# The first gate/up step of each feed-forward block as eight plain block products, with the token block differences made behind it

### What is the reference?

```python
def rms_norm(x, g):
    xf = x.astype(jnp.float32)
    y = xf * lax.rsqrt(jnp.mean(xf * xf, axis=-1, keepdims=True) + NORM_EPS)
    return (y * g.astype(jnp.float32)).astype(x.dtype)

def swiglu(h, w_gate_up, w_down):            # D_MODEL = 1024, D_FF = 2816
    gu = h @ w_gate_up
    return (jax.nn.silu(gu[..., :D_FF]) * gu[..., D_FF:]) @ w_down

for layer in range(DEPTH):                   # DEPTH = 2
    ...                                      # the mixer, x += mixer(rmsnorm(x))
    xp = xp + swiglu(rms_norm(xp, norm_ffn[layer]), w_gate_up[layer], w_down[layer])
    xs = xs + swiglu(rms_norm(xs, norm_ffn[layer]), w_gate_up[layer], w_down[layer])
```

### Which lines change?

The first step of each layer's gate/up part no longer uses the seven products. TensorE takes eight plain block products per group, a slice of 128 rows at a time over four banks, directly with the scaled tokens and the raw weight blocks. The weight sums of that step, the additions that combine its results, and the copies for them are gone. The token block differences (`operand_difference`) are still made, as steps 1 to 10 use them: three per row of the first half before the step, the others during it. The first step's four gate weight remainders are made by GpSimd, the four of up by VectorE. Step 1 is taken out of the loop, as it has waits of its own for the differences. The last block's norm total is asked of TensorE after the second slice of the first group, rather than after the fourth product. The memory places of the scaled tokens change with it. The diff, cut to its core:

```diff
...
+            low("lower", 3)
             late(TAIL + 2)
             add(TAIL + 3)
-            operand_second(dve, f, 0, 0)
-            low(1, 3)
-            operand_second(dve, f, 0, 1)
-            low(2, 0)
-            weight_low(2)
-            operand_second(dve, f, 0, 2)
-            low(2, 1)
-            operand_second(dve, f, 0, 3)
-            low(2, 2)
+            differences("E1")
+            differences("T1")
             late(TAIL + 3)
             add(TAIL + 4)
-            weight_low(3)
-            low(2, 3)
-            low(3, 0)
-            low(3, 1)
-            weight_low(4)
             add(TAIL + 5)
-            low(3, 2)
-            low(3, 3)
+            differences("T2")
 
...
+            for k in range(4):
+                plain_low(pool, f, "G", k)
...
+        def plain_source(k):
+            m, kh = PLAIN[k]
+            return rawg[m][:, 512 * kh:512 * kh + 512]
+
+        def plain_high(act, f, kind, k):
+
+            raw_ready(act, f, kind, 0)
+            c = PLAIN_SLOT[kind][k]
+            if kind == "G":
+                act.wait_ge(w_used, BEFORE[layer_of(f)] + (2, 2, 3, 3)[c] + 1)
+            elif k < 3:
+                act.wait_ge(w_used, BEFORE[layer_of(f)] + KT)
+            else:
+                f["gu_ps"].wait(act, 10)
+            act.activation(Rh[c][:, :], plain_source(k), ACT.Copy).then_inc(f["w_high"].sem, 1)
+
+        def plain_low(eng, f, kind, k):
+            c = PLAIN_SLOT[kind][k]
+            f["w_high"].wait(eng, 4 * KINDS[kind] + k + 1)
+            eng.tensor_tensor(Rl[c][:, :], plain_source(k), Rh[c][:, :].bitcast(F32), ALU.subtract).then_inc(f["low_pool"].sem, 1)
 
...
-        def operand_second(dve, f, h, j):
-
-            f["x_sum"].wait(dve, MADE[h] + 12)
-            f["x_lo"].wait(dve, BEGUN[h] + 4 + j + 1)
-            dve.tensor_tensor(quarter(h, j, 0), quarter(h, j, 3), quarter(h, j, 0), ALU.subtract).then_inc(f["x_sum"].sem, 1)
-
-        def operand_ends(dve, f, h, k):
-
-            j = ENDS[h][k]
-            dve.tensor_tensor(quarter(h, j, 1), quarter(h, j, 3), quarter(h, j, 1), ALU.subtract).then_inc(f["x_sum"].sem, 1)
-            f["x_lo"].wait(dve, BEGUN[h] + 8 + j + 1)
-            dve.tensor_tensor(quarter(h, j, 0), quarter(h, j, 2), quarter(h, j, 0), ALU.subtract).then_inc(f["x_sum"].sem, 1)
...
+        def operand_difference(dve, f, kind, h, j):
+
+            b11, b12 = upper[h][j][:, 0:HN], upper[h][j][:, HN:HT]
+            b21, b22 = lower[h][j][:, 0:HN], lower[h][j][:, HN:HT]
+            if kind == "E1":
+                f["x_lo"].wait(dve, split("lower", h, j))
+                out, first, second, op = b22, b22, b12, ALU.subtract
+            elif kind == "T1":
+                out, first, second, op = b12, b12, b11, ALU.subtract
+            elif kind == "T2":
+                f["x_sum"].wait(dve, made("T1", h, j))
+                out, first, second, op = b11, b22, b11, ALU.add
+            else:
+                f["x_sum"].wait(dve, made("T2", h, j))
+                out, first, second, op = b21, b21, b11, ALU.subtract
+            dve.tensor_tensor(out, first, second, op).then_inc(f["x_sum"].sem, 1)
...
         def loop_steps(eng, step):
             step(0)
-            with eng.Fori(1, STEPS - 1) as i:
+            step(1)
+            with eng.Fori(2, STEPS - 1) as i:
                 step(i)
             step(STEPS - 1)
...
-                if kind == "G" and is_first(i):
-                    f["x_lo"].wait(pe, BEGUN[h] + 4 * PHASES[c])
+                if kind == "G" and isinstance(i, int) and i == 1 and c in PART_OF:
...
+            def plain(grp):
+                w, h = divmod(grp, 2)
+                kind = "GU"[w]
+                for a in range(KT):
+                    kh, j = divmod(a, 4)
+                    if h == 0 and j == 0:
+                        f["low_pool"].wait(pe, 4 * w + 2 * kh + 2)
+                    if kind == "G":
+                        f["x_lo"].wait(pe, split("lower" if kh else "upper", h, j))
+                    for bank, (m, n) in enumerate(((0, 0), (0, 1), (1, 0), (1, 1))):
+                        if a == 0 and kind == "U":
+                            f["silu"].wait(pe, 4 * h + (0, 1, 3, 2)[bank] + 1)
+                        elif a == 0 and 4 * h + bank < 6:
+                            positive_wait(pe, ps_free, NB * KT - 5 + 4 * h + bank)
+                        elif a == 0:
+                            norm["root"].wait(pe, {2: 1, 3: NB}[bank])
+                        c, out = PLAIN_SLOT[kind][m + 2 * kh], ps[:, 4 * h + bank, 0:HN]
+                        cols, at = slice(j * P, (j + 1) * P), slice(HALVES[h] + n * HN, HALVES[h] + (n + 1) * HN)
+                        nc.tensor.matmul(out, Rh[c][:, cols], Xh[:, a, at], start=a == 0, stop=False)
+                        nc.tensor.matmul(out, Rh[c][:, cols], Xl[:, a, at], start=False, stop=False)
+                        last = nc.tensor.matmul(out, Rl[c][:, cols], Xh[:, a, at], start=False, stop=a == KT - 1)
+                    if a > 0:
+                        last.then_inc(f["gu_ps"].sem, 1)
+                    if grp == 0 and a == 0:
+                        release_unit(pe, ps_done, NB * KT)
+                    if grp == 0 and a == 1:
+                        last_total(pe, norm)
+
             def step(i):
                 for grp in range(4):
-                    for c in range(7):
-                        product(i, grp, c)
-                        if is_first(i) and grp == 0 and c == 0:
-                            release_unit(pe, ps_done, NB * KT)
-                        if is_first(i) and grp == 0 and c == 3:
-                            last_total(pe, norm)
+                    if is_first(i):
+                        plain(grp)
+                    else:
+                        for c in range(7):
+                            product(i, grp, c)
...
                 def silu(h, x):
-                    f["comb"].wait(act, i * 28 + 7 * h + READY[x])
                     if is_first(i):
+                        f["gu_ps"].wait(act, 7 * h + 7)
                         f["x_moved"].wait(act, 16)
...
+                if is_first(i):
+                    norm_root(act, norm, NB - 1)
+                    for j in range(4):
+                        operand_high(act, f, "upper", 1, j)
+                    for k in range(3):
+                        plain_high(act, f, "U", k)
+                    for j in range(4):
+                        operand_high(act, f, "lower", 1, j)
+                    for x in range(4):
+                        silu(0, x)
+                    plain_high(act, f, "U", 3)
+                    for j in ENDS[0]:
+                        operand_high(act, f, "T2", 0, j)
+                    for j in (2, 3):
+                        operand_high(act, f, "E", 0, j)
+                    for x in range(4):
+                        silu(1, x)
...
+                    f["low_pool"].wait(act, 8)
+                    act.sem_inc(f["w_high"].sem, 6)
+                    act.sem_inc(f["copied"].sem, 8)
+                    for c in range(3):
+                        high(act, f, "G", 1, c)
...
                 if is_first(i):
-                    def low(h, phase, k):
-                        operand_low(dve, f, h, phase, k)
-
...
-                    low_pool(dve, f, "G", 0, 5)
-                    low(0, 4, 3)
-                    low_pool(dve, f, "G", 0, 6)
-                    f["low_dve"].wait(dve, 3)
-                    early(0)
+                    def low(kind, h, j):
+                        operand_low(dve, f, kind, h, j)
+
...
                     norm_rstd(dve, norm, NB - 1)
                     norm["rstd"].wait(dve, NB)
-                    f["x_lo"].wait(dve, BEGUN[1])
-                    operand_rows(dve, f, g, 1, 0)
-                    operand_rows(dve, f, g, 1, 1)
-                    low(1, 0, 0)
-                    operand_rows(dve, f, g, 1, 2)
-                    low(1, 0, 1)
                     dve.wait_ge(w_used, BEFORE[layer_of(f)] + KT)
-                    operand_rows(dve, f, g, 1, 3)
...
+                    rows("upper", 0)
+                    rows("upper", 1)
+                    low("upper", 1, 0)
+                    rows("upper", 2)
+                    low("upper", 1, 1)
+                    rows("upper", 3)
+                    low("upper", 1, 2)
+                    rows("lower", 0)
+                    low("upper", 1, 3)
+                    rows("lower", 1)
+                    low("lower", 1, 0)
+                    plain_low(dve, f, "U", 0)
+                    rows("lower", 2)
+                    low("lower", 1, 1)
+                    plain_low(dve, f, "U", 1)
+                    rows("lower", 3)
+                    low("lower", 1, 2)
+                    plain_low(dve, f, "U", 2)
+                    for j in ENDS[0]:
+                        operand_difference(dve, f, "E0", 0, j)
+                    low("lower", 1, 3)
```

(176 more changed lines are left out.)

186 lines of the change are left out of this document (47 added, 139 removed).

### What does the profiler show before the change?

How to read it: one execution, slowest core, us unless ns; L and a number is a source line. 1 busy time by engine, 2 the same in 40 slices (tenths; PEclk the granted TensorE clock), 3 DMA queues, 4 the chain that set the end, 5 groups by cost and what they waited for, 6 DMA issues and landing times.

```text
span 2443.3 us, 49268 instructions
## 1 busy us (share of the span) xinstructions
PE 2376.7 (97%) x17923; PEld 2180.3 (89%) x17923; DVE 1626.2 (67%) x3366; ACT 925.3 (38%) x1947; POOL 678.7 (28%) x513
## 2 busy tenths in 40 slices
PE   8999999999997999999999999999899999999999
PEld 6877776666897999999999987999799999999999
DVE  3468647777269777777586860552977777767865
ACT  5211146666234333333343451322433333334443
POOL 5234225665621222222000042416022222220000
PEclk9999999999999999999999999999999999999999
DMA  5222248777212323242564521101133333326544
GB/s 183 67 77 92 96 145 261 237 239 210 74 40 57 110 85 115 79 122 75 185 212 152 157 91 35 53 19 52 53 105 94 100 100 94 106 79 231 185 154 156
DMA packets 278580, 291.74 MB, mean 119 GB/s; under 512 B 34092, under 2 KB 176172, under 8 KB 278165
## 3 DMA queue, kind: packets, MB, share of 16 engines
q1 hardware_dynamic: 261636, 265.37, 35.7%
q10 hardware_dynamic: 16784, 24.25, 2.7%
HBM read 227.64 MB, written 61.92 MB: 119 GB/s over the span
## 4 chain that ended last, share of the span: by engine, by line
PE 65%; DVE 5%; DMA 3%; POOL 2%; issue 1%; ACT 1%; SPq 0%; POOLq 0%; DVEq 0%; ACTq 0%
PE ps L2269 12%; PE ps L2271 11%; PE ps L2270 11%; PE ps L562 10%; PE ps L2298 5%; PE ps L2299 5%; PE ps L2300 5%; DMA kept_rows<-in_w_down 1%; PE ps L607 1%; PE ps L609 1%; PE ps L608 1%; POOL Wl L421 1%; POOL Wh L418 1%; DMA late_raw<-in_w_down 1%; DMA down_raw<-in_w_down 1%
## 5 line engine op out<-in xcount | busy, mean ns | idle before, releaser
L2269 PE MATMUL ps<-Xh,Rh 128*128 128x258 f32 x1408 | 401.1, 285 | 17.7 <-DVE Xl L2114 16.3
L2271 PE MATMUL ps<-Xh,Rl 128*128 128x258 f32 x1408 | 399.0, 283 | 0.0
L2270 PE MATMUL ps<-Xl,Rh 128*128 128x258 f32 x1408 | 398.2, 283 | 0.0
L2269 PEld LDWEIGHTS ps<-Xh,Rh 128*128 128x128 f32 x1408 | 267.8, 190 | 19.8 <-DVE Xl L2114 17.7
L2270 PEld LDWEIGHTS ps<-Xl,Rh 128*128 128x128 f32 x1408 | 267.6, 190 | 0.3
L2271 PEld LDWEIGHTS ps<-Xh,Rl 128*128 128x128 f32 x1408 | 267.1, 190 | 0.0
L2298 PE MATMUL ps<-hidden_ring,Rh 128*128 128x258 f32 x880 | 251.2, 285 | 7.2 <-DVE hidden_ring L2222 5.5
L2299 PE MATMUL ps<-hidden_ring,Rh 128*128 128x258 f32 x880 | 250.0, 284 | 0.0
L2300 PE MATMUL ps<-hidden_ring,Rl 128*128 128x258 f32 x880 | 248.9, 283 | 0.0
L2006 POOL TENSOR_TENSOR Rl<-raw,Rh 128x512 fp32r<-128x512 f32 x88 | 122.2, 1399 | 412.3 <-ACT Rh L2002 412.3
L607 PE MATMUL ps<-Wh,Xh 128*128 128x512 f32 x512 | 202.6, 396 | 0.5 <-POOL Wl L421 0.5
(11 more groups left out here) (362 smaller groups left out, 6430.2 us busy)
## 6 DMA issues: line engine op xcount, KB each, us to landing
hidden_late<-h_dram SPq DMA_DIRECT2D x96, 258.0 KB, 3.3
raw<-in_w_gate_up SPq DMA_DIRECT2D x48, 512.0 KB, 7.2
h_dram<-hsum SPq DMA_DIRECT2D x22, 1032.0 KB, 4.4
rawu<-in_w_gate_up SPq DMA_DIRECT2D x40, 512.0 KB, 5.0
down_raw<-in_w_down SPq DMA_DIRECT2D x66, 256.0 KB, 3.3
kring_home<-in_cache_a_k SPq DMA_DIRECT2D x64, 256.0 KB, 3.5
ring<-in_cache_a_v SPq DMA_DIRECT2D x64, 256.0 KB, 3.6
hidden_rest<-h_dram SPq DMA_DIRECT2D x46, 258.0 KB, 3.4
```

What stands on the lines that cost most here:

```text
L2269: nc.tensor.matmul(out, Rh[c][:, cols], xh, start=j == 0, stop=False)
L2270: nc.tensor.matmul(out, Rh[c][:, cols], xl, start=False, stop=False)
L2271: last = nc.tensor.matmul(out, Rl[c][:, cols], xh, start=False, stop=j == 3)
```

### What were the times without the change?

| | |
|---|---|
| time, median of 3 runs | 2448.3 us (2444.8 to 2448.46) |
| the profiled execution's own time | 2445.15 us |
| its span in the profile | 2443.3 us |
| PE (TensorE matmul) busy | 2376.7 us, 97% of the span |
| DVE (VectorE) busy | 1626.2 us, 67% |
| ACT (ScalarE) busy | 925.3 us, 38% |
| POOL (GpSimd) busy | 678.7 us, 28% |
| granted TensorE clock, mean of the span | 0.992 of full speed |

### What did the forecast say?

VectorE was taken to bound each layer's first gate/up step, TensorE the steady part. Lost time, added matmuls and remaining waits summed as -34.9 + 11.5 + 8 = -15.4 us, giving 2433 us, 8 times in 10 between 2422 and 2445.

### What happened to the run time?

The kernel now needs 0.8% less time.

The time fell from 2448.3 to 2426.08 us (2424.96 to 2429.57); the ratio is 0.992, with a 95% interval of 0.990 to 0.9939. The prediction was 2433 us, faster.

The account below looks back on a forecast made before the run.

Parts of the forecast that it names:

- What bounded the kernel: At each layer's first gate/up step VectorE sets the pace, busy 28.8 and 28.5 us of 30; elsewhere TensorE does.
- 34.9 us are lost in the two 30 us stretches: Around both first gate/up steps, idle time and lowered clock cost TensorE 16.7 and 18.2 us, counted as gain.
- The added 96 matmuls cost 11.5 us: In the first steps, 48 more matmuls a layer add 11.5 us in all, lying fully on the path.
- 8 us of waits remain: TensorE waits some 2 us late in the second group, about 2 around first SiLUs and hand-over: 4 us a layer.
- VectorE needs 15.3 us behind the reciprocal: For the second token half, scalings, remainders, weight remainders and differences take 15.3 us; TensorE can start after the first.
- The norm's total is asked for after 24 matmuls, not 48: In the first half's group, covering 11.5 us, the total is requested after 24 matmuls; no separate gain was given.
- The strongest way to the other side: At step 1's start TensorE meets the moved work, clock lowered: 12 us a layer lost, +0.6 us, 2449 us; no chance given.

### Why was the prediction right, and which terms were off?

The main cause: in the first gate/up step of each layer TensorE no longer waits for the token factors of the second half of the tokens. VectorE makes them behind the reciprocal of the norm. Before, the last token remainder was ready 22.6 us after the reciprocal's end (742.5 to 765.1), and each product asked for four rows at once. 49 VectorE operations stood in that time: 8 scalings, 16 differences, 20 remainders, those of the differences among them, and 5 additions that combine products. Now 23 stand there (8 scalings, 8 remainders, 3 up weight remainders, 4 differences of the other half), the last remainder is ready after 13.9 us (739.8 to 753.7), and a slice starts when its own row is there. TensorE's waits around the step fell from 13.3 to 1.9 us in the first layer, and its clock stayed at 1.00 from 740 to 770 us, where it had been 0.83. The first step of a layer went from 60.1 and 60.9 to 48.1 us, although it has 48 matmuls more.

The time lay in the predicted range of 2422 to 2445 us: 2433 us was forecast and 2426.08 measured, a gain of 15 us against one of 22, with an interval of 15 to 24. The terms are judged by a layer's gate/up part, from its first gate matmul to the first matmul of the down product in the trace: the two parts together became 19.1 us shorter. Point by point:

- *What bounded the kernel: VectorE's work for the first step, not TensorE.* Right, and shown. With 5.4 us of VectorE work put back into the second half's chain of each layer, the gate/up parts grew by 5.7 and 5.4 us and the time to 2439.24 us. With the rows asked for by four again they grew by 4.6 us each, 2436.39 us. With the old products kept, and only the gate weight remainders moved to GpSimd and the norm's total asked for early, they shrank by 0.9 and 1.7 us, 2446.52 us: the work on the gate weight remainders was not it.
- *34.9 us are lost in the two 30 us stretches, and would come free.* Right: those stretches now run at the steady pace, 252 matmuls in 30 us, full clock. A little more was lost outside them: the first steps are 12.0 and 12.8 us shorter with 11.5 us of matmuls added, so 36.3 us came free.
- *The added 96 matmuls cost 11.5 us, fully on the path.* They do take 11.5 us of TensorE's time, but nothing is to be had by leaving them out alone: with 96 matmuls fewer the kernel took 2427.69 us, as the change itself does, since TensorE then waited 6.1 us in step 1 for VectorE. VectorE has a chain of its own from the reciprocal to the start of step 1, through the differences of both halves, the weight sums and the gating, and it is as long as TensorE's step with the added matmuls. The sum counted the matmuls as TensorE's time and that was right for the balance; that they lie fully on the path was wrong.
- *8 us of waits remain, late in the second group, at the first SiLUs and at the hand-over to step 1.* This is the term that was mis-sized most, and in part it had the wrong place. No wait is left in the second group or at the first SiLUs. All of it is at the hand-over: TensorE waits 1.9 us a layer there, and step 1 is 2.8 us longer than before (43.3 us against 40.5), 5.6 us in all. The sum with these sizes is -36.3 + 11.5 + 5.6 = -19.2 us, and the gate/up parts measured -19.1.
- *VectorE needs 15.3 us behind the reciprocal.* Well estimated: 739.8 to 755.0 us with the fourth up weight remainder. But that one comes behind the last token row, which is ready after 13.9 us, and the second group begins 4.9 us after the reciprocal's end, so the rows keep some 1 us ahead where 2 us of wait were forecast.
- *The norm's total is asked for after 24 matmuls, not 48.* Named in the prediction, without a price. With it at 48 again the gate/up parts were 3.7 and 3.6 us longer and the time 2435.83 us. In the old order most of it was lost: there the reciprocal started only 1.0 us earlier with the total at 24, as VectorE was busy with the first half's factors when the root came. The new order made it count.
- *The strongest way to the other side, that TensorE meets the moved work at the start of step 1.* That is the place where the two engines now meet, with a wait of 1.6 us as the longest; it took back 2.8 us a layer, not the 12 that would have undone the gain.

These parts overlap: the longer chain, the rows by four and the late total took back 11.1, 9.2 and 7.3 us of the 19.1, more than all of it together, because each delays the same hand-over from VectorE to TensorE. How much of the 19.1 us is due to the differences, to their remainders or to the combining additions by themselves was not measured apart. The two traced executions themselves lie 15.5 us apart (spans of 2443.3 and 2427.8 us): outside the gate/up parts the one after is 3.6 us longer, and the medians of the whole time differ by 22.2. These stretches vary by up to 4.3 us between the runs, so no cause is given for this difference.

### What carries over to other kernels?

Count a stage's saved arithmetic only where the engine that does it is the one that sets the stage: here a scheme with one product in eight less cost time in the step where its operand work stood in front of the matmuls. What it saves in the later steps, where TensorE runs without a gap, was not tried. Operand work for later steps belongs behind the first use, handed over in pieces as small as the consumer takes. After such a change ask which two chains now end together; when they do, work taken off one of them alone buys nothing, as the 96 matmuls show, and a delay of the other can cost its whole length, as the 5.4 us of added VectorE work did.

### What did the runs show of the hardware?

A wait of TensorE costs more than its length when the clock goes with it. In the kernel with four rows asked for at a time, two waits of 0.7 and 1.9 us made the gate/up part 4.6 us longer. Behind the second one the matmuls started 0.21 us apart instead of 0.12, and from 752 to 754 us the granted clock was 0.50:

```profile
752.00:754.00 2.00, 2.00 (x11) 2.00 (x11) 2.00 (x6) 1.83 (x5) 0.00 (x0) 0.50 0.18 25
```

The 1.6 us wait of the kernel after left the clock at 1.00, and so did three waits of 0.8 us each in the second gate group of the kernel with the longer VectorE chain. The full clock is 2.4 GHz, so 0.50 is the lower of two levels, 1.2 and 2.4 GHz. The Trainium skill has just these two levels in "TensorE: Matmul & The Clock Gate", section "What's actually happening". The trace agrees: a value between them, as 0.83 over the 10 us from 748 us, is a mean over a stretch with both.

VectorE can be slowed beside GpSimd. In the kernel after, a weight sum took 1.67 us while GpSimd made a remainder, and the same sum for the next weights 0.69 us when it did not; that remainder took 2.08 us, one beside no weight sum 1.28 us (at 795.3 us). VectorE and GpSimd in two fences:

```profile
769.94 1.67 DVE L2030 TENSOR_TENSOR s<-s,raw 128x512 f32<-128x512 f32 x1
...
788.76 0.69 DVE L2030 TENSOR_TENSOR s<-s,rawu 128x512 f32<-128x512 f32 x1
```

```profile
768.98 2.08 POOL L2015 TENSOR_TENSOR Rl<-raw,Rh 128x512 fp32r<-128x512 f32 x1 [43.31 <-ACT Rh L2011]
780.52 5.24 POOL L2015 TENSOR_TENSOR Rl<-raw,Rh 128x512 fp32r<-128x512 f32 x3 [9.46 <-ACT Rh L2011]
```

The Trainium skill says in "SBUF — State Buffer", section "SBUF: two separate sides", that a VectorE operation with two SBUF inputs and a GpSimd operation take turns on one shared pair of ports, the later one waiting for the whole of the other; these times agree with that: the sum ends 0.55 us after the remainder. It matters here because the three GpSimd remainders of step 1, from 780.5 to 785.8 us, lie where VectorE's chain and TensorE meet. What they cost there was not tried.
